# The first value pairs of an expert layer placed between its last query blocks

### What does this kernel compute?

```python
q = (h @ w_q).reshape(B, S, PEER_HEADS, PEER_DKEY)
s1 = jnp.einsum('bshd,nd->bshn', q[..., :half], sub_keys_1)
s2 = jnp.einsum('bshd,nd->bshn', q[..., half:], sub_keys_2)
v1, i1 = lax.top_k(s1, PEER_TOPK)
v2, i2 = lax.top_k(s2, PEER_TOPK)
...
best, ci = lax.top_k(cand, PEER_TOPK)
...
expert_idx = ia * PEER_NKEYS + ib
gates = jax.nn.softmax(best, axis=-1)
...
u = expert_u[ix]
v = expert_v[ix]
a = jax.nn.gelu(jnp.einsum('td,thkd->thk', hx, u), approximate=False) * gx
return jnp.einsum('thk,thkd->td', a, v)
```

### Which lines change?

TensorE runs pair 0 of head 0 after query block 13, pair 1 after block 15, then head 7's scores, then the rest. ScalarE weighs pairs 0, 1 and 2 ahead of taking blocks 13, 14 and 15. GpSimd asks for head 1's rows 0 and 1 ahead of head 0's rows 14 and 15. VectorE takes head 7's scores inside head 0's work, after its sixth pair, instead of ahead of the fifth. The scores of heads 4 and 5 go to PSUM banks 6 and 7, as banks 4 and 5 hold the value sums by then. `weigh` and VectorE's `both_scores` are only moved up in the text.

```diff
-            bank = (6 if t else 4) if h == 0 else (4, 5, 4, 5, 4, 5, 6, 7)[h]
+            bank = (6 if t else 4) if h == 0 else (4, 5, 4, 5, 6, 7, 6, 7)[h]
...
+            def pair(g, even, p, last=False):
+
+                pool.wait_ge(S("v_used"), (g - 1) * EK + 2 * p + 2)
+                pool.sem_inc(S("tick"), 1)
+                for j in (2 * p, 2 * p + 1):
+                    gather(j, even, "last_row" if last and j == LAST_J else None)
+
             def first_head():
 
                 pool.wait_ge(S("rows_ready"), 1)
                 for j in range(EK):
+                    if j == EK - 2:
+
+                        pool.wait_ge(S("rows_ready"), 2)
+                        pair(1, 1, 0)
...
-            def head(g, even, last=False):
+            def head(g, even, last=False, done=0):
 
                 pool.wait_ge(S("rows_ready"), g + 1)
                 pool.sem_inc(S("tick"), 1)
-                for p in range(PAIRS):
-
-                    pool.wait_ge(S("v_used"), (g - 1) * EK + 2 * p + 2)
-                    pool.sem_inc(S("tick"), 1)
-                    for j in (2 * p, 2 * p + 1):
-                        gather(j, even, "last_row" if last and j == LAST_J else None)
+                for p in range(done, PAIRS):
+                    pair(g, even, p, last)
 
             first_head()
-            with pool.Fori(1, N_HEAD - 1, 2) as g:
+            head(1, 1, done=1)
+            head(2, 0)
+            with pool.Fori(3, N_HEAD - 1, 2) as g:
                 head(g, 1)
                 head(g + 1, 0)
...
-            pe.wait_ge(S("scores"), NT * (EH - 2))
-            head(0, 0, first=True, pairs=range(0, 2))
+            for b in range(2, 16):
+                product_parted(("pq", b), x2_hi, x2_lo, n=T + 2)
+                if b % 2 == 0 and b > 2:
+                    head_scores(b // 2 - 1)
+                if b == 13:
+
+                    pe.wait_ge(S("scores"), NT * 4)
+                    head(0, 0, first=True, pairs=range(0, 1))
...
+            head(0, 0, first=True, pairs=range(1, 2))
             head_scores(7)
             head(0, 0, first=True, pairs=range(2, PAIRS))
...
+                if b >= 13:
+                    weigh(0, b - 13, 0)
                 if b >= 4:
 
                     act.wait_ge(S("score_mm"), 2 * (b // 2 - 1))
...
-            weigh(0, 0, 0)
-            weigh(0, 1, 0)
+            weigh(0, 3, 0)
             copy_shifted(EH - 1)
-            for p in range(2, PAIRS):
+            for p in range(4, PAIRS):
                 weigh(0, p, 0)
...
+                    if first and p == 5:
+                        both_scores(EH - 1)
+                    if p in (5, 6):
+                        look_up(p - 5)
...
             dot(0, 0, 0, 3)
-            both_scores(7)
             head(0, 0, 0, first=True)
```

### Where does the old version spend its time?

How to read it: one execution, slowest core, us unless ns; L and a number is a source line. 1 busy time by engine, 2 the same in 40 slices (tenths; PEclk the granted TensorE clock), 3 DMA queues, 4 the chain that set the end, 5 groups by cost and what they waited for, 6 DMA issues and landing times. The chain is left out here.

```text
span 1386.1 us, 19575 instructions
## 1 busy us (share of the span) xinstructions
PE 1218.9 (88%) x6990; PEld 912.4 (66%) x6990; DVE 1069.4 (77%) x2156; ACT 613.5 (44%) x1258; POOL 281.1 (20%) x278
## 2 busy tenths in 40 slices
PE   4999999999988887787777777778899999999997
PEld 3999999999933332232222322333599999999997
DVE  6897668787869877777777777776699968999656
ACT  4576365745334333323333333233563255554445
POOL 1000000001335544444344434442000000000000
PEclk8999999999999999999999999999999999999999
DMA  9946525754999999999999999999743455554460
GB/s 394 379 167 247 213 99 206 273 200 154 377 366 409 427 427 428 427 427 427 427 426 428 427 427 427 428 428 427 324 176 136 152 182 183 183 183 167 176 236 31
DMA packets 54912, 416.63 MB, mean 301 GB/s; under 512 B 6050, under 2 KB 6690, under 8 KB 8371
## 3 DMA queue, kind: packets, MB, share of 16 engines
q0 software_dynamic: 36864, 268.45, 46.3%
q1 hardware_dynamic: 17648, 146.78, 28.8%
q10 hardware_dynamic: 322, 0.36, 0.1%
HBM read 414.52 MB, written 1.05 MB: 300 GB/s over the span
## 5 line engine op out<-in xcount | busy, mean ns | idle before, releaser
L1042 PE MATMUL ps<-arena 128*128 128x512 f32 x512 | 236.0, 606 | 62.5 <-ACT arena L1508 62.5
L1042 PE MATMUL ps<-ring,arena 128*128 128x512 f32 x444 | 209.5, 619 | 51.3 <-ACT arena L1508 51.1
L1042 PEld LDWEIGHTS ps<-arena 128*128 128x128 f32 x512 | 93.5, 191 | 202.7 <-ACT arena L1508 102.5
L2180 DVE CUSTOM_DVE_ANT_0 arena<-arena 128x1024 f32<-128x1024 f32 x128 | 151.5, 1222 | 94.9 <-DMA arena<-in_experts,rowid 91.8
L1042 PEld LDWEIGHTS ps<-ring,arena 128*128 128x128 f32 x444 | 84.8, 198 | 174.1 <-issue 90.2
L634 POOL DMA_INDIRECT arena<-in_experts,rowid x128 | 126.3, 987 | 359.2 <-DVE rowid L2107 191.0
L714 PE MATMUL ps<-h_hi,w_lo 128*128 128x256 f32 x704 | 196.4, 279 | 0.0
L713 PE MATMUL ps<-h_hi,w_hi 128*128 128x256 f32 x672 | 188.1, 280 | 1.9 <-DVE xT L2467 1.7
L1501 ACT ACTIVATE arena<-arena 128x2 f32<-128x2 f32 x126 | 25.6, 203 | 366.8 <-DVE arena L2180 366.6
L715 PE MATMUL ps<-h_lo,w_hi 128*128 128x256 f32 x672 | 186.4, 277 | 0.0
L2180 DVE CUSTOM_DVE_ANT_0 ring<-ring,arena 128x1024 f32<-128x1024 f32 x112 | 133.4, 1223 | 30.5 <-DMA ring<-in_experts,rowid 20.3
(11 more groups left out here) (397 smaller groups left out, 2549.4 us busy)
## 6 DMA issues: line engine op xcount, KB each, us to landing
ring<-in_early_w SPq DMA_DIRECT2D x44, 1024.0 KB, 5.0
arena<-in_ada_w SPq DMA_DIRECT2D x24, 1024.0 KB, 7.6
arena<-in_up_w SPq DMA_DIRECT2D x11, 2048.0 KB, 7.6
arena<-in_z_w SPq DMA_DIRECT2D x8, 2048.0 KB, 8.3
arena<-in_down_w SPq DMA_DIRECT2D x8, 1408.0 KB, 5.9
arena<-in_o_w SPq DMA_DIRECT2D x2, 2048.0 KB, 7.6
arena<-in_pg_w SPq DMA_DIRECT2D x2, 2048.0 KB, 7.8
arena<-in_early_w SPq DMA_DIRECT2D x3, 1024.0 KB, 6.8
```

Source lines behind the costliest of these rows:

```text
L1042: mm = pe.matmul(BK[4 + 2 * t + b], diag[:, j, :], rows[j][:, D + b * 512:D + (b + 1) * 512], start=first and j == 0, stop=last and j == ( ...
L2180: v.tensor_tensor_reduce(out=u, in0=u, in1=h2tok[:, t, :], scale=1.0, scalar=0.0, op0=ALU.mult, op1=ALU.add, accum_out=dots[:, even, j:j + ...
```

### How long did it take before?

| | before |
|---|---|
| median of 3 runs | 1389.82 us (1388.37 to 1392.85) |
| profiled execution | 1387.9 us |
| its span | 1386.1 us |
| TensorE busy | 1218.9 us (88%) |
| VectorE busy | 1069.4 us (77%) |
| ScalarE busy | 613.5 us (44%) |
| GpSimd busy | 281.1 us (20%) |
| gathers of expert rows | 268.45 MB, 46.3% of 16 engines' span |
| HBM read | 414.52 MB |

### What happened to the run time?

New time over old: 0.9956, so close to no change.

Timed side by side in 12 runs each, the kernel took 1380.47 us median (1378.85 to 1384.72) with the change and 1387.94 us (1383.04 to 1392.85) before: ratio 0.9956, interval 0.9938 to 0.9974. That ratio is 6.1 us of 1387.94 us, between 3.6 and 8.6; the two medians alone lie 7.5 us apart. The profiled execution took 1378.91 us, with a span of 1377.2 us.

What follows compares the result with a forecast made beforehand. Transfers of expert rows were taken to bound the kernel; of 7.8 us lost to starved transfers (5.3 + 2.5), 0.6 us stays, so 1389.8 - 7.2 = 1382.6 us, 8 in 10 between 1379.8 and 1386.6 us.

Steps and rivals of the forecast that it cites:

- That transfers bind the stage, not the engines: From about 428 us to the last expert row, transfers bind at 427 GB/s; a byte moved earlier moves the end.
- That pair 0 between the query blocks delays head 0's last two rows by 3.6 us: On TensorE, the value pair run after query block 13 delays block 15, and so those rows, by 3.6 us.
- That head 1's first two rows fill the hole until they come: In the expert-row transfers, two rows asked for near 376.5 instead of 387.3 us give 4.9 us of transfer.
- 0.6 us of a shortfall of 7.8 us stays: Starved transfers at 378 to 393 and 393 to 428 us lose 5.3 and 2.5 us; 7.2 us is gained.
- That VectorE no longer stands, and so frees the later slots ahead of need: VectorE's 11.3 us wait for head 7's scores before dot products goes, so later row slots come free early.
- The way to the other side: Pair 0 delays query blocks 14 and 15 by 3.6 us, transfers stay starved, near 1393.4 us; slower given 0.06.

### Why was the prediction right, and what it had off?

The main cause of the measured 6.1 us (0.44%, interval 0.26 to 0.62%) is that the transfers of expert rows bind this stage, and that GpSimd can now ask for two of head 1's rows while head 0's last two still wait for query block 15. The stage, from the first gather to the last row's landing, took 646.6 us before and 641.0 us after. With all of the change but that order, so that GpSimd again asked for all of head 0's rows first, it took 646.6 us: the whole 5.6 us was gone. In the 55 us in question, 40.5 to 95.5 us behind the first gather, the transfers fell short of the 427 GB/s of the long stretch behind by 7.9 us in time before the change and by 2.0 us after it. In all six kernels, the four with parts of the change among them, the stage less this shortfall stayed within 1.4 us.

- **That transfers bind the stage, not the engines.** Right. In the kernel with GpSimd's order put back, TensorE and VectorE kept the order of the change and were as busy, and the stage took 646.6 us, as before it. The long stretch moves 427 GB/s at a DMA busy share of 1.01. The Trainium skill, "DMA: Bandwidth & Descriptors", section "Where 436 GB/s comes from", names 435.2 GB/s as the ceiling of the ports into SBUF; the 427 GB/s here are 98% of it. The same section has reads from HBM into SBUF bound near 358 GB/s; this trace, with one core running, moved 427, and the measurement decides.
- **That pair 0 between the query blocks delays head 0's last two rows by 3.6 us.** Right: the first of the two (row 14) was asked for 3.4 us later.
- **That head 1's first two rows fill the hole until they come, and that 0.6 us of a shortfall of 7.8 us stays.** Right in kind, off in size; this is the term that was mis-sized, as 2.0 us stayed. In the first 10 us of the 55 the shortfall was 5.8 us without the early rows (measured with GpSimd's order put back). Two rows are 4.9 us of transfer, which would leave 0.9; 1.4 us were left, and 0.5 us in the next 10 us. In both the DMA engines' busy share was 1.00, at 365 and 405 GB/s. So the hole was filled, and what stayed is, by that share, a lower rate of busy engines, which the forecast's sum did not tell from missing requests.
- **That VectorE no longer stands, and so frees the later slots ahead of need.** Right in what came of it, not quite in the wait. The 11.25 us for head 7's scores went, but VectorE now stands 4.12 us for head 6's scores instead of 0.59, as these come behind pair 0 now; the forecast left that out. Moving head 7's scores alone, on the kernel before, took the shortfall of the last 35 us from 2.0 us to none. Putting only that back into the change gave a shortfall of 2.9 us there, part of which may be that execution's: behind a TensorE wait of 3.7 us its granted clock was 0.66 over 10 us, against 0.83 in another kernel behind the same wait.
- **The way to the other side**, in which the early rows only change places and the stream stays starved, for a kernel 3.6 us slower. It did not come with the change, but its core is real: with TensorE's and ScalarE's new order alone (pair 0 behind block 13, nothing else moved) the shortfall of the first 10 us grew from 3.1 to 5.8 us, that of the next 10 us closed from 2.8 to 0.2, and the kernel took 1389.4 us against 1389.49 before.

So no part earns the gain alone. In the profiles TensorE's and ScalarE's order without the others is worth 1.0 us of stage, VectorE's part alone (the place of head 7's scores) 2.6, and the two together nothing; with GpSimd's order and without VectorE's part it is 3.4, and all three bring 5.6 us.

These sizes rest on one profile of each kernel, and some of the difference to the trace of before is that trace's own. There TensorE stood 1.8 us ahead of the first value pairs and then ran at a granted 0.50, which is 1.2 GHz, for some 3 us: the two pairs took 8.80 us. In the kernel with only head 7's scores moved, behind the same 1.8 us, the clock stayed at 1.00 (2.4 GHz), and they took 7.11 us. So up to 1.7 us of the shortfall before, and of each gain above, may be that execution's alone; how often the clock falls so is not known. The forecast's 7.8 us were read from that trace. Pairs 0 and 1 have no such wait in the whole change.

That the time came out near the forecast is in part luck. The gain was smaller than forecast, 6.1 us by the ratio instead of 7.2, but the kernel before ran at 1387.94 us beside it and not at the 1389.82 us that the forecast started from. And of the 8.9 us between the two profiles only 5.6 lie in the stage; the rest lies ahead of it and behind it. The predicted ratio was 1382.6/1389.82 = 0.9948, the measured one 0.9956.

### What carries over to other kernels?

Where one queue's transfers bind a long stage, count its shortfall against its full rate window by window, from the first request on: the sum bounds what a change of order can win there, and the busy share of the DMA engines beside it tells how much of it was time without requests. A request that waits for an engine should not be issued ahead of one whose data could move now. Look for later requests whose room is free, and move the work that frees it forward only together with the requests: the one without the other moved the hole here and did not close it. An engine's wait may cost nothing while the queue holds rows, and cost time once it is dry. The same 4.07 us of VectorE stood before a window at 426 GB/s with TensorE's and ScalarE's order alone, and before one at 392 GB/s in the change without VectorE's part.

### What did the runs show that was not expected?

The time outside the stage differs from profile to profile by more than half of the effect. The first gather was asked for between 334.40 and 337.75 us in the six profiles, and from the last row's landing to the end of the span it took 400.9 to 405.6 us. The latter is in no order with the edits. The two earliest gathers, at 334.40 and 334.49 us, are those of the two kernels that hold both TensorE's and VectorE's parts; whether that is chance or goes with the edits, one profile of each can't tell. Reading the stage from its own first request keeps these differences out, but how much the stage itself varies between executions of one kernel is not known, so its differences of 1 us between kernels are not shown to be real.

The same first two value pairs, behind the same wait of 1.81 us, met a granted clock of 0.50 in one execution and 1.00 in another. The microsecond from 382 us on, as windows, in the kernel before and then in the kernel before with only head 7's scores moved on VectorE; the clock is the third number from the end:

```profile
382.00:383.00 1.00, 1.00 (x3) 0.48 (x2) 0.00 (x0) 0.20 (x1) 0.13 (x1) 0.50 0.74 270
```

```profile
382.00:383.00 1.00, 1.00 (x4) 0.52 (x3) 0.79 (x4) 0.00 (x0) 0.00 (x0) 1.00 0.97 385
```

TensorE counts as fully busy in both, so its busy share hides the difference; the number of instructions and the clock show it. The Trainium skill, "TensorE: Matmul & The Clock Gate", part 1 on the clock gate, says that the number of matmuls which run at the low clock varies from run to run of one kernel. The two executions, of two kernels with the same program on TensorE, agree with that.
